# Router logits taken from the raw stream inside two projection loops, normed rows in natural order, page sums ahead of a wait

## The chip, the core and the metric

The kernel runs on one core of a Trainium2 chip. The metric is the device time of one execution in microseconds (us), from three runs of the kernel before. The core's engines run side by side, each through its own list of instructions: PE (TensorE, matrix products and transposes), DVE (VectorE), ACT (ScalarE), POOL (GpSimd) and SP (SyncE, which here only issues transfers). They wait for each other through semaphores; transfers (DMA) run in 16 engines of their own.

## What is computed

One inference step of a two-layer decoder, in float32, for 512 prompt rows and 8 decode rows of width 1024. Layer 0 mixes by a gated MLP, layer 1 by differential attention over keys and values that are projected once between the layers (the decode rows also over 32 cached pages of 128 rows). Each layer ends in a mixture of 16 experts in 4 groups, with two experts per row. Cut to the parts that the change touches:

```
def rms_norm(x, g):
    return x * rsqrt(mean(x * x, -1) + 1e-6) * g

def hierarchical_moe(h, w_rg, b_rg, w_re, b_re, w_gate, w_up, w_down):
    g_prob = softmax(h @ w_rg + b_rg)                 # 4 groups
    p_grp, grp = top_k(g_prob, 1)
    e_logits = (einsum('td,gde->tge', h, w_re) + b_re)[grp]   # 4 experts of that group
    e_val, e_idx = top_k(e_logits, 2)
    gate = softmax(e_val) * p_grp
    hid = silu(h @ w_gate[e]) * (h @ w_up[e])
    return sum(gate * (hid @ w_down[e]))

x = x + (u * spatial_gate(v)) @ w_gmlp_o                         # layer 0, "back" projection
x = x + hierarchical_moe(rms_norm(x, norm_ffn[0]), ...)
k, v, q = rms_norm(x, norm_kv) @ w_k, ... @ w_v, rms_norm(x, norm_mix[1]) @ w_q
x = x + rms_norm(attention(q, k, v), subln_gain) * c @ w_attn_o   # layer 1, output projection
x = x + hierarchical_moe(rms_norm(x, norm_ffn[1]), ...)
y = rms_norm(x, norm_final)
```

## The kernel before

Rows lie on the 128 partitions, in four prompt tiles and a fifth tile of 8 decode rows: `x[P, 5, 1024]`. Every engine's list is written out by hand, with semaphores between them; there is no scheduler, so the order of the code is the order on each engine.

Matrix products go in chunks of 128 output columns: `product` (L1040) multiplies a chunk of weights (128 x 1024) with the transposed activations (520 columns in two halves), each as three products of high and low parts, 48 matmuls. ACT makes the high parts (`high`), DVE the low parts (`low`, lines L1461 and, with a gain, L1464), one chunk ahead. The result comes out with features on partitions; ACT copies it (L824) and PE turns it back into rows (`turn_back`, four 128 x 128 transposes and one for the decode rows, L1061 and L1062), and DVE adds it to x (`add_chunk`, L1587 and L1589).

The stages in time: loads and the first norm; 48 chunks of the gated MLP's first product, with the gating on DVE and POOL; the gated output projection, 24 products in 8 output chunks; norm 1, router and experts of layer 0; norm 2 and 24 products for keys, values and queries; attention; the attention output projection, 8 products; norm 3, router and experts of layer 1; the last norm.

Norm 1 and norm 3 begin when the projection's last chunk has been added. `norm_v` and `norm_a` take the sums of squares (L749 on ACT, L1424 on DVE), the root and its reciprocal, then ACT writes the normed rows `xn` tile by tile (L757), with the 1024 features of a row reordered as 8 blocks of 128 (every eighth feature in a block). PE transposes each tile (`norm_t`, L1088), DVE multiplies the gain in (L1454), and PE takes the 20 router logits of the tile (`logits`, L1069, 8 matmuls a tile). When all five tiles are through, DVE adds the router's bias and goes through the routing (`first_max` begins at L1611). The normed rows are stored to `h_dram`; POOL gathers each expert's rows from it by indices (L630), and PE transposes these 128 rows in 8 blocks (`turn_rows`, L1200) ahead of the expert's products (L1212, L1235).

The router weights are loaded at the start by three of the small loads that ACT issues (L720), and ten DVE copies (L1490, L1492) put them in place. POOL does nothing until the gated MLP's gating (L603, then L609).

During the key, value and query products, DVE also sums the products of the query with 24 of the cached pages (`sum_page`, L1839); POOL makes these products (L677) two buffers ahead, and each waits for the sum that frees its buffer. DVE's list per chunk is: `low` of the next chunk, wait for PE's turn of the chunk before, its copies out of PSUM (L1855 to L1858), page sums.

## Time and profile before

| what | us |
| --- | --- |
| median of three runs | 1405.08 (1401.23 to 1406.29) |
| the profiled execution | 1404.25, its span 1402.4 |
| PE busy in it | 1167.4 (83%) |
| DVE busy | 775.4 (55%) |
| ACT busy | 594.3 (42%) |
| POOL busy | 236.6 (17%) |

The trace covers one execution. Times in it count from the span's start. "Granted clock" is the share of the full TensorE clock (2.4 GHz) that the chip granted in a stretch; its two levels are 1.2 and 2.4 GHz. Matmul durations in the trace overlap, so the distance between starts is what one costs. A transpose is a matmul in which the data to be turned is the weight that PE loads; an fp32 matmul appears as two records where the program has one, in some forms.

### The profile page before, as it was taken

Reading aid. Unit: us, or ns where it says so; the run is one execution under the profiler, and the core shown is the slowest. Engines: PE = TensorE matmul, PEld = TensorE weight load, DVE = VectorE, ACT = ScalarE, POOL = GpSimd, SP = SyncE. Lnnn points to the kernel's source line nnn. Section 1 sums busy time; section 2 is a strip of 40 time slices with the busy share of each in tenths; the row PEclk is TensorE's granted clock in tenths of the full one; section 3 lists DMA queues with packets and bytes.
Section 4 is the critical chain, followed back from the end, with each engine's and each line's share of the span. In section 5 each row is a group of like instructions: output and inputs, shape, how many; then the busy total and the mean of one; then the engine's idle time right before and its main releaser. Section 6 shows DMA issues by size and latency. Waiting matters only on the chain. (4 is left out here: it accounts for less than half of the span.)

```text
span 1402.4 us, 20417 instructions
## 1 busy us (share of the span) xinstructions
PE 1167.4 (83%) x7743; PEld 1012.8 (72%) x7743; DVE 775.4 (55%) x1262; ACT 594.3 (42%) x1147; POOL 236.6 (17%) x139
## 2 busy tenths in 40 slices
PE   1799999999899976799991798884797975899990
PEld 1799999999899976566661798883544975666660
DVE  2432336454512234677774547996867334677775
ACT  4545452323212243355534554332776252455542
POOL 0000007000000000242410005545200001133410
PEclk9899999999999985899995899996798985899995
DMA  8222232222222221599995026756267121599955
GB/s 245 75 91 79 71 105 91 76 76 91 94 91 91 91 92 60 182 369 352 358 336 204 31 93 213 252 193 239 74 231 250 61 83 49 208 367 350 368 193 202
DMA packets 108517, 237.66 MB, mean 169 GB/s; under 512 B 14342, under 2 KB 72990, under 8 KB 100238
## 3 DMA queue, kind: packets, MB, share of 16 engines
q1 hardware_dynamic: 86960, 209.99, 41.7%
q0 software_dynamic: 10352, 20.67, 4.1%
q10 hardware_dynamic: 11126, 5.93, 1.5%
q8 instruction: 52, 0.85, 0.2%
q14 instruction: 27, 0.22, 0.1%
HBM read 225.51 MB, written 27.56 MB: 180 GB/s over the span
## 5 line engine op out<-in xcount | busy, mean ns | idle before, releaser
L1050 PE MATMUL ps<-hT_parts,wh 128*128 128x260 f32 x1280 | 366.8, 287 | 0.0
L1050 PEld LDWEIGHTS ps<-hT_parts,wh 128*128 128x128 f32 x1280 | 246.7, 193 | 0.0
L1048 PE MATMUL ps<-x_parts,wh 128*128 128x260 f32 x768 | 222.1, 289 | 8.6 <-ACTq L770 7.9
L1049 PE MATMUL ps<-x_parts,ring_parts 128*128 128x260 f32 x768 | 217.9, 284 | 0.0
L1461 DVE TENSOR_TENSOR ring_parts<-ring,wh 128x1024 fp32r<-128x1024 f32 x80 | 100.4, 1257 | 212.2 <-ACT wh L731 206.9
L1048 PE MATMUL ps<-V_parts,wh 128*128 128x260 f32 x512 | 148.0, 289 | 7.7 <-DVE ring_parts L1461 7.5
L1048 PEld LDWEIGHTS ps<-x_parts,wh 128*128 128x128 f32 x768 | 146.1, 190 | 9.0 <-ACTq L770 8.0
L1049 PE MATMUL ps<-V_parts,ring_parts 128*128 128x260 f32 x512 | 146.5, 286 | 0.0
L1049 PEld LDWEIGHTS ps<-x_parts,ring_parts 128*128 128x128 f32 x768 | 146.0, 190 | 0.0
L1048 PE MATMUL ps<-U_parts,wh 128*128 128x260 f32 x384 | 114.0, 297 | 22.4 <-DVE ring_parts L1464 22.4
L851 ACT ACTIVATE V_parts<-ring 128x2048 fp32r<-128x2048 f32 x64 | 121.2, 1913 | 21.2 <-DMA ring<-in_w_e_up 20.0
L1235 PE MATMUL ps<-ring,U 128*128 128x512 f32 x256 | 115.3, 593 | 1.5 <-issue 1.5
L731 ACT ACTIVATE wh<-ring 128x1024 fp32r<-128x1024 f32 x80 | 83.9, 1050 | 75.0 <-PE ps L1050 75.0
L1049 PE MATMUL ps<-U_parts,ring_parts 128*128 128x260 f32 x384 | 111.8, 291 | 0.0
L1050 PE MATMUL ps<-U_parts,wh 128*128 128x260 f32 x384 | 109.7, 286 | 0.0
L1212 PE MATMUL ps<-V_parts,wh 128*128 128x512 f32 x256 | 103.6, 405 | 1.5 <-issue 1.4
L1048 PEld LDWEIGHTS ps<-V_parts,wh 128*128 128x128 f32 x512 | 98.5, 192 | 8.5 <-issue 8.2
L1464 DVE SCALAR_TENSOR_TENSOR ring_parts<-ring,gains,wh 128x128 fp32r<-128x128 f32 x192 | 83.2, 502 | 31.4 <-ACT wh L734 31.3
L1212 PE MATMUL ps<-V_parts 128*128 128x512 f32 x256 | 100.5, 393 | 0.0
L1049 PEld LDWEIGHTS ps<-V_parts,ring_parts 128*128 128x128 f32 x512 | 98.5, 192 | 0.0
L1048 PEld LDWEIGHTS ps<-U_parts,wh 128*128 128x128 f32 x384 | 75.9, 198 | 25.2 <-issue 22.1
L859 ACT ACTIVATE wh<-U 128x1024 fp32r<-128x1024 f32 x32 | 33.9, 1059 | 135.1 <-DVE U L1705 135.1
(271 smaller groups left out, 2244.0 us busy)
## 6 DMA issues: line engine op xcount, KB each, us to landing
ring<-in_w_e_gate SPq DMA_DIRECT2D x32, 1024.0 KB, 10.5
ring<-in_w_e_up SPq DMA_DIRECT2D x32, 1024.0 KB, 13.4
ring<-in_w_e_down SPq DMA_DIRECT2D x32, 1024.0 KB, 8.4
ring<-in_w_uv SPq DMA_DIRECT2D x24, 1024.0 KB, 5.6
ring<-in_cache_k SPq DMA_DIRECT2D x32, 512.0 KB, 4.4
ring<-in_cache_v SPq DMA_DIRECT2D x32, 512.0 KB, 5.9
ring<-in_w_gmlp_o SPq DMA_DIRECT2D x12, 1024.0 KB, 5.2
V<-pairs_dram SPq DMA_DIRECT2D x8, 1024.0 KB, 8.8
```

Of the source, the lines that this page charges most:

```text
L731: s.activation(wh[:, chunk % 2], w, ACT.Copy).then_inc(split_hi, 1)
L851: s.activation(gu_h[k % 2][:, :, m * DE:(m + 1) * DE], ringslot(b + m, (DC, DE)), ACT.Copy)\
L859: s.activation(wh[:, k % 2], xsT[:, k % 2], ACT.Copy).then_inc(moe_xh, 1)
L1048: pe.matmul(to, wh[:, chunk % 2, c, :], x_h, start=first and c == 0, stop=False)
L1049: pe.matmul(to, w[:, c, :], x_h, start=False, stop=False)
L1050: ins = pe.matmul(to, wh[:, chunk % 2, c, :], rhs_l(c, half), start=False, stop=last and c == DC - 1)
L1212: ins = pe.matmul(ps[0:SLOTS, 2 + q, :], x_[:, q, c, :], w_[:, c, :], start=c == 0 and w_ is gu_h[q] and x_ is wh, stop=c == DC - 1 and x_ ...
L1235: ins = pe.matmul(ps[0:SLOTS, 4 + 2 * q + half, :], hid[:, q, f, :], w[:, f, half * 512:(half + 1) * 512], start=f == 0, stop=f == 1)
L1461: e.tensor_tensor(low_parts(b, half), w, plain(wh[:, chunk % 2]), ALU.subtract).then_inc(split_lo, 1)
L1464: ins = e.scalar_tensor_tensor(low_parts(b, half)[:, c, :], w[:, c, :], gains[:, gain, c:c + 1], plain(wh[:, chunk % 2, c, :]), ALU.mult, ...
```

## The change

The router's logits are taken from x before the norm, since the norm's factor is one number per row: `logits = rstd * (x @ (gain * w)) + bias`. In both projection loops PE turns each finished 128-column chunk of x (`turn_x`), ACT copies it out (`x_evac`) and takes the chunk's part of the sums of squares (`x_squares`), and PE adds the chunk's part to the logits (`logits`). After the last chunk, `moe_norm_v` sums the squares' parts and makes the factor, and DVE applies factor and bias in one instruction a tile. ACT writes the normed rows after that, in their natural order of features (`xnat`), for the gather alone; PE then turns the gathered rows through a view that takes every eighth feature (`xs_turned`). The router weights are loaded by POOL after the first product, straight into place, with the norm's gain beside them, which DVE multiplies in. Both turned chunks now use one PSUM bank instead of two. In the key, value and query stage the page sums stand ahead of the wait for the turn.

```diff
         e0 = 5 * D
-        xs = take(U, e0, (2, DC, P))
+        xnat = take(U, 0, (5, D))
+        xs = take(U, e0, (2, D))
+        xs_turned = xs.rearrange("p k (f c) -> p k c f", c=DC)
         xsT = take(U, e0 + 2 * D, (2, DC, SLOTS))
...
+            g.wait_ge(mm, done(0))
+            g.dma_start(wgain[:, :, :], a["norm_ffn"].rearrange("l (c p) -> p l c", p=P),
+                        allow_slow_non_contiguous=True).then_inc(ld_r, 16)
+            for l in range(2):
+                g.dma_start(wr[:, l, :, 0:NEG], a["w_router_group"][l].rearrange("(c p) g -> p c g", p=P),
+                            allow_slow_non_contiguous=True).then_inc(ld_r, 16)
+                for q in range(NEG):
+                    g.dma_start(wr[:, l, :, NEG + 4 * q:NEG + 4 * q + 4],
+                                a["w_router_expert"][l, q].rearrange("(c p) e -> p c e", p=P),
+                                allow_slow_non_contiguous=True).then_inc(ld_r, 16)
             g.wait_ge(uv_ev, GC + 1)
...
-                    (wrg_st, a["w_router_group"].rearrange("l (p c) g -> p l (c g)", c=DC)),
-                    (wre_st[:, 0], a["w_router_expert"][0].rearrange("g (p c) e -> p g (c e)", c=DC)),
-                    (wre_st[:, 1], a["w_router_expert"][1].rearrange("g (p c) e -> p g (c e)", c=DC)),
                     (rbias[:, :, 0:NEG], bcast_rows(a["b_router_group"], "l g -> (l g)", P, 2)),
...
+            def x_evac(layer, n):
+
+                to = (xT_go, xT_ao)[layer]
+                s.wait_ge(back_xt, DC * layer + n + 1)
+                if n >= 2:
+                    s.wait_ge(moe_lg, DC * layer + n - 1)
+                s.activation(to[:, n % 2, 0:SEQ], ps[:, 5, :], ACT.Copy)
+                s.activation(to[:, n % 2, SEQ:T], ps[:, 6, 256:256 + NB], ACT.Copy).then_inc(back_xe, 1)
+
+            def x_squares(layer, n):
+
+                s.wait_ge(back_add, DC * layer + n + 1)
+                s.wait_ge(back_sq, DC * layer + n)
+                for t in range(3 if n == DC - 1 else 0, 5):
+                    r = rows_of(t)
+                    ins = s.activation((sq_go, sq_ao)[layer][0:r, t, :], x[0:r, t, n * P:(n + 1) * P], ACT.Square,
+                                       accum_out=ss8s[layer][0:r, t, n:n + 1])
+                ins.then_inc(back_sq, 1)
+
+            def moe_norm_a(layer):
+
+                s.wait_ge(norm_var, 2 * layer + 2)
+                s.activation(root[:, 0:5], ss[:, :], ACT.Sqrt).then_inc(norm_root, 1)
+                if layer == 1:
+                    s.wait_ge(rows_out, 16 * NT)
+                s.wait_ge(norm_rs, 2 * layer + 2)
+                for t in range(5):
+                    r = rows_of(t)
+                    s.activation(xnat[0:r, t, :], x[0:r, t, :], ACT.Copy, scale=rstd[0:r, t:t + 1]).then_inc(norm_xn, 1)
+
             for m in range(2, 3 * DC):
                 if m + 1 < 3 * DC:
                     high(GOC + m + 1, GO0 + (m + 1) // 6 * 3 + (m + 1) % 3, (m + 1) // 3 % 2)
+                if m == 3 * DC - 2:
+                    s.activation(root[:, 8:9], ones[:, 0:1], ACT.Sqrt)
                 if m % 3 == 2:
+                    if m >= 5:
+                        x_evac(0, m // 3 - 1)
+                        x_squares(0, m // 3 - 1)
                     copy_out(GOC + m, m // 3, 0)
+            x_evac(0, DC - 1)
+            x_squares(0, DC - 1)
...
-            norm_a(1, lambda e, t: e.wait_ge(back_add, DC) if t == 0 else None)
+            moe_norm_a(0)
...
             for n in range(DC):
                 if n + 1 < DC:
                     high(AOC + n + 1, AO0 + (n + 1) // 2, (n + 1) % 2)
+                if n >= 2:
+                    x_evac(1, n - 2)
+                    x_squares(1, n - 2)
                 copy_out(AOC + n, n, DC)
-            s.wait_ge(rows_out, 16 * NT)
-            norm_a(3, lambda e, t: e.wait_ge(back_add, 2 * DC) if t == 0 else None)
+                if n == DC - 2:
+                    s.activation(root[:, 8:9], ones[:, 0:1], ACT.Sqrt)
+            x_evac(1, DC - 2)
+            x_squares(1, DC - 2)
+            x_evac(1, DC - 1)
+            x_squares(1, DC - 1)
+            moe_norm_a(1)
...
+            def product(chunk, pair, w, rhs_h, rhs_l, i=0, first=True, last=True, part=None):
+
+
+                if part != 1:
+                    pe.wait_ge(split_lo, i * 12 + (chunk + 1))
+                for c in range(DC) if part is None else range(part * DC // 2, (part + 1) * DC // 2):
                     for half in range(2):
                         to = ps[:, 2 * pair + half, 0:HALF]
...
             def turn_back(n, before):
 
                 pe.wait_ge(back_cp, before + n + 1)
-                if n >= 2:
-                    pe.wait_ge(back_add, before + n - 1)
-                turn(vtmp[:, n % 2, :], 4 + n % 2, 6 + n % 2).then_inc(back_tp, 1)
+                if n >= 1:
+                    pe.wait_ge(back_xe, before + n)
+                turn(vtmp[:, n % 2, :], 4, 6).then_inc(back_tp, 1)
+
+            def turn_x(n, layer):
+
+                pe.wait_ge(back_add, DC * layer + n + 1)
+                if n >= 1:
+                    pe.wait_ge(back_xe, DC * layer + n)
+                for t in range(NT):
+                    pe.transpose(ps[:, 5, t * P:(t + 1) * P], x[:, t, n * P:(n + 1) * P], ident)
+                pe.transpose(ps[:, 6, 256:256 + NB], x[0:NB, NT, n * P:(n + 1) * P], ident[0:NB, 0:NB])\
+                    .then_inc(back_xt, 1)
+
+            def logits(n, layer):
+
+                if n == 0:
+                    pe.wait_ge(prep_r, 1)
+                pe.wait_ge(back_xe, DC * layer + n + 1)
+                for t in (0, 1, 2, 4, 3):
+                    ins = pe.matmul(ps[0:rows_of(t), 7, t * 20:(t + 1) * 20], (xT_go, xT_ao)[layer][:, n % 2, cols_of(t)],
+                                    wr[:, layer, n, :], start=n == 0 and t == 0, stop=n == DC - 1 and t == 3)
+                ins.then_inc(moe_lg, 1)
...
-                if n >= 1:
-                    turn_back(n - 1, 0)
+                    if n >= 1:
+                        (turn_back, turn_x, logits)[kb](n - 1, 0)
             turn_back(DC - 1, 0)
+            turn_x(DC - 1, 0)
+            logits(DC - 1, 0)
...
                     for c in range(DC):
                         ins = pe.transpose(ps[:, c // 4, (c % 4) * SLOTS:(c % 4 + 1) * SLOTS],
-                                           xs[0:SLOTS, k % 2, c, :], ident[0:SLOTS, 0:SLOTS])
+                                           xs_turned[0:SLOTS, k % 2, c, :], ident[0:SLOTS, 0:SLOTS])
...
-            norm_t(1, 9, 0)
-            pe.wait_ge(norm_ev, 18)
             moe_t(0)
-            norm_t(2, 18)
+            norm_t(2, 9)
...
             for n in range(DC):
                 if n >= 2:
                     pe.wait_ge(back_cp, DC + n - 1)
-                product(AOC + n, n % 2, low_parts(AO0 + n // 2, n % 2), of(oh), of(hT_parts))
+                product(AOC + n, n % 2, low_parts(AO0 + n // 2, n % 2), of(oh), of(hT_parts), part=0)
+                if n >= 2:
+                    logits(n - 2, 1)
                 if n >= 1:
                     turn_back(n - 1, DC)
+                product(AOC + n, n % 2, low_parts(AO0 + n // 2, n % 2), of(oh), of(hT_parts), part=1)
+                if n >= 1:
+                    turn_x(n - 1, 1)
+            logits(DC - 2, 1)
             turn_back(DC - 1, DC)
-            norm_t(3, 27, 1)
-            pe.wait_ge(norm_ev, 36)
+            turn_x(DC - 1, 1)
+            logits(DC - 1, 1)
             moe_t(1)
...
-            for layer in range(2):
-                e.tensor_copy(wr[:, layer, :, 0:NEG], wrg_st[:, layer, :].rearrange("p (c g) -> p c g", c=DC))
-                for q in range(NEG):
-                    e.tensor_copy(wr[:, layer, :, NEG + 4 * q:NEG + 4 * q + 4],
-                                  wre_st[:, layer, q, :].rearrange("p (c k) -> p c k", c=DC))
...
+                if c == 2:
+                    e.wait_ge(ld_r, 16 * N_ROUTER)
+                    e.tensor_tensor(wr[:, :, :, :].rearrange("p l c k -> p (l c) k"),
+                                    wr[:, :, :, :].rearrange("p l c k -> p (l c) k"),
+                                    wgain[:, :, :].rearrange("p l c -> p (l c)").unsqueeze(2)
+                                    .broadcast_to([P, 2 * DC, 20]), ALU.mult).then_inc(prep_r, 1)
...
-            def add_chunk(n, q):
-
-                e.tensor_tensor(x[:, 0:NT, n], x[:, 0:NT, n], ps[:, 4 + q, :].rearrange("p (t f) -> p t f", t=NT),
+            def add_chunk(n):
+
+                e.tensor_tensor(x[:, 0:NT, n], x[:, 0:NT, n], ps[:, 4, :].rearrange("p (t f) -> p t f", t=NT),
                                 ALU.add)
-                e.tensor_tensor(x[0:NB, NT, n], x[0:NB, NT, n], ps[0:NB, 6 + q, 0:P], ALU.add)\
+                e.tensor_tensor(x[0:NB, NT, n], x[0:NB, NT, n], ps[0:NB, 6, 0:P], ALU.add)\
                     .then_inc(back_add, 1)
+
+            def moe_norm_v(layer):
+
+                last = slice((DC - 1) * P, D)
+                e.wait_ge(back_add, DC * (layer + 1))
+                for t in range(3):
+                    ins = e.tensor_tensor_reduce((sq_go, sq_ao)[layer][:, 5 + t, :], x[:, t, last], x[:, t, last], 1.0, 0.0,
+                                                 ALU.mult, ALU.add, ss8s[layer][:, t, DC - 1:DC])
+                link(e, ins)
+                e.wait_ge(back_sq, DC * (layer + 1))
+                link(e, e.tensor_reduce(ss[:, :], ss8s[layer], AX_X, ALU.add))
+                e.tensor_scalar(ss[:, :], ss[:, :], 1.0 / D, EPS, ALU.mult, ALU.add).then_inc(norm_var, 1)
+                e.wait_ge(norm_root, 2 * layer + 2)
+                link(e, e.reciprocal(rstd[:, :], root[:, 0:5]))
+                e.sem_inc(norm_rs, 1)
...
-                if m % 3 == 2 and m > 2:
+                if m % 3 == 1 and m > 2:
                     back_chunk(m // 3 - 1, 0)
...
-                e.wait_ge(moe_lg, layer + 1)
-                e.tensor_tensor(L[:, 0:NT, :], ps[:, 5, 0:NT * 20].rearrange("p (t k) -> p t k", t=NT),
-                                rbias[:, layer, :].unsqueeze(1).broadcast_to([P, NT, 20]), ALU.add)
-                link(e, e.tensor_tensor(L[0:NB, NT, :], ps[0:NB, 5, NT * 20:5 * 20], rbias[0:NB, layer, :], ALU.add))
+                e.wait_ge(moe_lg, DC * (layer + 1))
+                for t in range(5):
+                    r = rows_of(t)
+                    ins = e.scalar_tensor_tensor(L[0:r, t, :], ps[0:r, 7, t * 20:(t + 1) * 20], rstd[0:r, t:t + 1],
+                                                 rbias[0:r, layer, :], ALU.mult, ALU.add)
+                link(e, ins)
+                if layer == 0:
+                    e.wait_ge(gate_out, 16)
...
                 n = m - 1
+                for page in range(early_pages(n), early_pages(n + 1)):
+                    sum_page(page)
                 kind, h = divmod(n, DC)
                 e.wait_ge(kvq_tp, n + 1)
                 if kind == 1 and h >= 2:
...
                 e.tensor_copy(tok8[:, (2, 0, 1)[kind], h * P:(h + 1) * P], ps[0:NB, 6 + n % 2, 0:P])\
                     .then_inc(kvq_ev, 1)
-                for page in range(early_pages(n), early_pages(n + 1)):
-                    sum_page(page)
             e.wait_ge(kvq_ev, 3 * DC)
...
             back_chunk(DC - 1, DC)
-            e.wait_ge(rows_out, 16 * NT)
-            norm_v(3, lambda q, t: q.wait_ge(back_add, 2 * DC), [3], [hT])
+            moe_norm_v(1)
             moe_v(1)
```

On PE, from the end of layer 0's output projection to the first matmul of the routing, before (the last chunk turned back, then norm 1's transposes and logits by tile; `K` holds the identity, `U` the normed rows):

```order
L1061 MATMUL ps<-K,vtmp 128x128 x4
L1062 MATMUL ps<-K,vtmp 8x128
L1088 MATMUL ps<-K,U 128x128 x16
L1069 MATMUL ps<-wr,hT 128x20 x8
L1088 MATMUL ps<-K,U 128x128 x8
L1069 MATMUL ps<-wr,hT 128x20 x8
L1088 MATMUL ps<-K,U 128x128 x8
L1069 MATMUL ps<-wr,hT 128x20 x8
L1081 MATMUL ps<-K,U 128x8 x8
L1069 MATMUL ps<-wr,hT 128x20 x8
L1069 MATMUL ps<-wr,hT 8x20 x8
L1183 MATMUL ps<-V,K 128x96
```

and after, from the last matmul of the projection (`hT` now holds the turned chunks of x):

```order
L1111 MATMUL ps<-U_parts,wh 128x260
L1215 MATMUL ps<-wr,hT 128x20 x3
L1215 MATMUL ps<-wr,hT 8x20
L1215 MATMUL ps<-wr,hT 128x20
L1123 MATMUL ps<-K,vtmp 128x128 x4
L1124 MATMUL ps<-K,vtmp 8x128
L1205 MATMUL ps<-K,x 128x128 x4
L1206 MATMUL ps<-K,x 128x8
L1215 MATMUL ps<-wr,hT 128x20 x3
L1215 MATMUL ps<-wr,hT 8x20
L1215 MATMUL ps<-wr,hT 128x20
L1254 MATMUL ps<-V,K 128x96
```

The transposes of normed tiles and their logits are gone; a turn of x and five logit matmuls stand there for the last chunk, and the same pair stands between the products for each chunk before it.

On DVE, one stretch of the key, value and query stage, before (`low` of the next chunk, copies, sums):

```order
L1464 SCALAR_TENSOR_TENSOR ring_parts<-ring,gains,wh 128x128 x8
L1855 COPY U<-ps 128x512
L1858 COPY U<-ps 8x128
L1839 TENSOR_REDUCE V<-V 128x16 x2
L1464 SCALAR_TENSOR_TENSOR ring_parts<-ring,gains,wh 128x128 x8
```

and after:

```order
L1536 SCALAR_TENSOR_TENSOR ring_parts<-ring,gains,wh 128x128 x8
L1932 TENSOR_REDUCE V<-V 128x16 x2
L1950 COPY U<-ps 128x512
L1953 COPY U<-ps 8x128
L1536 SCALAR_TENSOR_TENSOR ring_parts<-ring,gains,wh 128x128 x8
```

The two page sums moved from behind the copies of a chunk to ahead of them, and so ahead of the wait for PE's turn.

## Rows read from the trace of the kernel before

**Rows 1.** Busy times by stretch: us, then PE, PEld, DVE, ACT, POOL, clock, DMA.

```profile
400.00:511.00 111.00, 111.00 (x932) 110.87 (x931) 27.29 (x30) 20.98 (x23) 0.00 (x0) 1.00 0.28 96
511.00:543.00 32.00, 23.63 (x130) 22.53 (x129) 10.32 (x22) 17.03 (x15) 1.80 (x1) 0.59 0.27 100
572.00:738.00 166.00, 162.39 (x659) 111.32 (x657) 125.81 (x127) 85.87 (x92) 51.48 (x28) 0.99 0.87 325
860.00:960.00 100.00, 83.04 (x630) 79.87 (x629) 85.25 (x135) 30.87 (x93) 51.98 (x21) 0.93 0.61 207
```

**Rows 2.** Timeline of the start (start, duration, engine, line, operation).

```profile
7.93 3.77 ACTq L720 DMA_DIRECT2D V<-in_w_router_expert  x2
...
44.88 0.42 DVE L1492 COPY wr<-V 128x32 f32<-128x32 f32 x4
...
46.36 0.58 PE L1048 MATMUL ps<-x_parts,wh 128*128 128x260 f32 x1 [7.88 <-ACTq L770]
```

**Rows 3.** POOL's groups by form: count, busy us, mean ns of one, idle before.

```profile
L630 POOL DMA_INDIRECT U<-h_dram,idx_i x32 | 60.6, 1892 | 109.5 <-PE ps L1200 68.2 <-DVE idx_i L1678 37.2 <-issue 4.1
...
L615 POOL DMA_DIRECT2D x<-in_x_prompt x4 | 2.2, 549 | 137.0 <-PE ps L1155 137.0
```

**Rows 4.** Timelines of ACT and POOL at three places.

```profile
55.17 0.60 ACT L788 ACTIVATE vtmp<-ps 128x520 f32<-128x520 f32 x1 [4.84 <-PE ps L1050]
...
208.32 22.41 POOL L609 TENSOR_TENSOR V<-V,gss 128x512 f32<-128x512 f32 x18 [6.35 <-DVE gss L1528]
...
559.90 2.19 POOL L630 DMA_INDIRECT U<-h_dram,idx_i  x1 [18.64 <-DVE idx_i L1678]
```

**Rows 5.** The page's DMA queues: packets, MB, share of 16 engines' span.

```profile
q10 hardware_dynamic: 11126, 5.93, 1.5%
```

**Rows 6.** Timelines of PE, ACT and DVE, norm 1 and router.

```profile
511.14 0.60 PE L1061 MATMUL ps<-K,vtmp 128*128 128x128 f32 x4
...
518.71 10.43 ACT L757 ACTIVATE U<-x,rstd 128x1024 f32<-128x1024 f32 x5 [0.26 <-DVE rstd L1430]
...
524.72 3.44 PE L1069 MATMUL ps<-wr,hT 128*128 128x20 f32 x16
...
543.75 0.17 DVE L1611 TENSOR_REDUCE V<-V 128x5 f32<-128x20 f32 x1
```

**Rows 7.** Timelines of DVE and POOL in the key, value and query stage.

```profile
897.07 0.69 DVE L1855 COPY U<-ps 128x512 f32<-128x512 f32 x1 [0.27 <-PE ps L1062]
...
907.56 2.17 DVE L1464 SCALAR_TENSOR_TENSOR ring_parts<-ring,gains,wh 128x128 fp32r<-128x128 f32 x8
...
914.76 2.32 DVE L1839 TENSOR_REDUCE V<-V 128x16 f32<-128x1024 f32 x2
...
917.02 5.60 DVE L1464 SCALAR_TENSOR_TENSOR ring_parts<-ring,gains,wh 128x128 fp32r<-128x128 f32 x8
...
954.83 0.69 DVE L1857 COPY U<-ps 128x512 f32<-128x512 f32 x1 [6.32 <-PE ps L1062]
...
961.66 1.22 DVE L1839 TENSOR_REDUCE V<-V 128x16 f32<-128x1024 f32 x1 [1.08 <-POOL V L677]
...
916.11 4.78 POOL L677 TENSOR_TENSOR V<-ring,wT 128x1024 f32<-128x1024 f32 x2 [4.12 <-DVE V L1839]
```

**Rows 8.** Groups by form from 511 to 543 us, ACT: strided and contiguous.

```profile
L757 ACT ACTIVATE U<-x,rstd 128x1024 f32<-128x1024 f32 x4 | 8.4, 2164 | 0.3 <-DVE rstd L1430 0.3
...
L749 ACT ACTIVATE U<-x 128x1024 f32<-128x1024 f32 x2 | 2.1, 1048 | 1.8 <-DVE x L1589 1.8
```

**Rows 9.** Timelines of PE and DVE, norm 3 and router.

```profile
1140.63 0.60 PE L1061 MATMUL ps<-K,vtmp 128*128 128x128 f32 x4
...
1172.22 0.17 DVE L1611 TENSOR_REDUCE V<-V 128x5 f32<-128x20 f32 x1
```

**Rows 10.** Timeline of PE, two turns of gathered rows, one expert apart.

```profile
596.60 1.03 PE L1200 MATMUL ps<-K,U 128*128 128x128 f32 x8
...
606.61 1.03 PE L1200 MATMUL ps<-K,U 128*128 128x128 f32 x8
```

More of the change, by code:

```diff
@@ L620, in moe_rows @@
                 before = layer * NE
-                g.wait_ge(norm_ev, 18 + 18 * layer)
+                g.wait_ge(mm, done((AOC + DC if layer else KVQC) - 1))
                 g.memset(xs, 0.0).then_inc(moe_xs0, 1)
@@ L1039, in _ @@
         def _(pe):
-            def product(chunk, pair, w, rhs_h, rhs_l, i=0, first=True, last=True):
-                pe.wait_ge(split_lo, i * 12 + (chunk + 1))
-                for c in range(DC):
+            def product(chunk, pair, w, rhs_h, rhs_l, i=0, first=True, last=True, part=None):
+                if part != 1:
+                    pe.wait_ge(split_lo, i * 12 + (chunk + 1))
+                for c in range(DC) if part is None else range(part * DC // 2, (part + 1) * DC // 2):
                     for half in range(2):
@@ L1051, in product @@
                                         start=False, stop=last and c == DC - 1)
-                ins.then_inc(mm, 1)
+                if part != 0:
+                    ins.then_inc(mm, 1)
             def of(t):
@@ L1062, in turn, with norm_t @@
                 return pe.transpose(ps[0:NB, sbank, 0:P], src[:, SEQ:T], ident)
-            def norm_t(n, evs, layer=None):
-                def logits(t):
-                    pe.wait_ge(norm_ev, evs + min(2 * t + 2, 9))
-                    for c in range(DC):
-                        ins = pe.matmul(ps[0:rows_of(t), 5, t * 20:(t + 1) * 20], hT[:, c, cols_of(t)],
-                                        wr[:, layer, c, :], start=c == 0, stop=c == DC - 1)
-                    if t == NT:
-                        ins.then_inc(moe_lg, 1)
+            def norm_t(n, evs):
                 for t in range(5):
-                    if layer is not None and t >= 2:
-                        logits(t - 2)
                     pe.wait_ge(norm_xn, 5 * n + t + 1)
@@ L1090, in norm_t @@
                         ins.then_inc(norm_tp, 1)
-                if layer is not None:
-                    logits(NT - 1)
-                    logits(NT)
             pe.wait_ge(ld_c, 16)
@@ L1280, in moe_t @@
                                 ins = pe.matmul(ps[:, half, :], at_slot[0:rows_of(n), 0, n, :],
[L1281 to L1282 removed]
+                                                xnat[0:rows_of(n), n, half * 512:(half + 1) * 512], start=n == 0, stop=n == 4)
                         ins.then_inc(o["pe"], 1)
@@ L1425, in norm_v @@
                                            ALU.mult, ALU.add, ss[:, t:t + 1]).then_inc(norm_sq_v, 1)
-                e.wait_ge(norm_sq_a, sum(len(scalar_tiles(m)) for m in range(n + 1)))
-                e.wait_ge(norm_sq_v, sum(len(vector_tiles(m)) for m in range(n + 1)))
+                e.wait_ge(norm_sq_a, sum(len(scalar_tiles(m)) for m in range(0, n + 1, 2)))
+                e.wait_ge(norm_sq_v, sum(len(vector_tiles(m)) for m in range(0, n + 1, 2)))
                 e.tensor_scalar(ss[:, :], ss[:, :], 1.0 / D, EPS, ALU.mult, ALU.add).then_inc(norm_var, 1)
```

38 lines of the change are left out of this document (21 added, 17 removed).

## The prediction

> **What bounds the kernel now.** I read the page's span and tenths first (PE busy 83% of 1402.4 us), then the busy times by stage, then the timelines of the stages in which PE is not full. The reader should see four kinds of stage in [rows 1]. In the gated output projection (400 to 511 us) PE is busy for 111.00 of 111 us: any instruction added to PE there lengthens the kernel by itself. In 511 to 543 us, the norm and router ahead of layer 0's experts, PE's busy 23.63 us are at a mean granted clock of 0.59, close to the lower of the two levels (1.2 GHz), and everything waits on one chain. In the expert stage PE is busy for 162.39 of 166 us and the DMA share is 0.87: PE bounds it, DMA is close behind. In the second part of the key, value and query products (860 to 960 us) PE is idle for 17 us while DVE is busy for 85.25.
>
> The sum is made against the profiled execution: 1404.25 us, of which 1402.4 is span. It lies 0.83 below the median of 1405.08, so no correction is made.
>
> **The start: -4 us.** Three of the small loads leave ACT's queue (two of them take 3.77 us there) and DVE loses ten small copies, of which each of two groups of four takes 0.42 [rows 2]. Both stand ahead of work that PE's first product, at 46.36, waits for. A load that needs almost 2 us to issue looks like one held back by a full queue; then taking it out only shifts the wait to the next. So ACT gains between 0 and 5.7 us (three at that price), I take 3, and with the copies 4. Bounds: 0.8 to 6.5.
>
> **Eleven loads on POOL, beside product work: 0.** They fetch the router weights and gains in 2048 + 10 x 1024 = 12,288 pieces of 4 or 16 bytes, issued when the first product is done, by ACT's reading of it at 55.17 [rows 4]. POOL's next computing is at 208.32. That leaves 153 us, 12.5 ns a piece. No row shows such a load. The nearest: POOL's plain loads of 128 rows take 549 ns, 4.3 ns a row (53 us in all); its indirect loads of 128 rows take 1892 ns, 14.8 ns a row (182 us) [rows 3]. As for the transfer, queue q10, which carried the small loads of the start, took 1.5% of 16 engines' span for 11,126 packets [rows 5], 0.03 us of one engine each, so 12,288 take 23 us over 16 engines. I take the plain loads' row, since these are plain loads: hidden by POOL's idle time; without that cover see rival D. DVE's added multiply of the weights by the gain is one instruction of 320 elements a partition, in a stage where PE is the bound: 0.
>
> **Layer 0, projection loop and router: -13.6 us.** Added on PE per chunk: one turn of x (four transposes take 0.60 us, and the small fifth lies beside the fourth) and five logit matmuls. Eight of those, 16 records in the trace, took 3.44 us at about half clock, 0.215 a record [rows 6]; at the full clock half of that, so ten records take 1.08. Seven chunks lie in the full loop: 7 x 1.68 = +11.8. ACT's new copies (some 0.8 a chunk) and squares (five of some 0.45), estimates from its 0.60 for 520 columns at 55.17 [rows 4], fit beside the chunk's 14 us of PE, where ACT is busy for 20.98 of 111 us [rows 1]; so do DVE's.
>
> Taken away: from the last product's end (511.14) to the first router reduction (543.75) is 32.6 us [rows 6]. In it are five strided copies in 10.43 us, and after each PE's transposes and logits. The new tail, from the last product's end: logits of chunk 6 to 1.0, turn back to 1.7, add to 2.7, turn of x to 3.4, ACT's copy to 4.2, the last logits to 5.4; beside them the squares of chunk 7, sum, root and reciprocal to 6.2; five multiply-adds of some 0.18 to 7.2. That is 25.4 less, and with the loop -13.6. The normed rows are still needed for the gather, but ACT writes them beside the routing, contiguous, five of about 1.05 us [rows 8], to about 11.5. The indices took 16.2 us from the first reduction to POOL's first gather at 559.90 [rows 4], so they come at about 23: some 10 us are left for the stores, and nothing is late.
>
> **Page sums ahead of the wait: -12 us.** DVE's split of the next weights takes 2.17 us alone, and 5.60 when it meets POOL's two multiplies (4.78) [rows 7]. Before, the order is split, copies out of PSUM, page sums; the sums release POOL just as the next split begins. A chunk with two sums costs DVE 5.6 + 0.9 + 2.3 = 8.8 us, against 6.3 for PE (48 matmuls of 0.119, as 932 in 111 us in [rows 1], and a turn of 0.6). From the copy at 897.07 to that at 954.83 lie seven chunks, 8.25 us each. After the change the sums stand before the wait for PE's turn, so POOL multiplies while DVE waits: 2.17 + 2.3 + 0.9 = 5.4 us, plus what of POOL's 4.78 is left over, about 1.9 where two sums stand together. I expect 7.2 a chunk, over nine chunks -9.5. The last sums, one of which waited for POOL at 961.66, trail by less: -2.5. Bounds: 0, if DVE now waits for POOL's products before it copies and so holds PE's buffers, to -17, PE's idle time in the window [rows 1].
>
> **Layer 1, attention output and router: -12.3 us.** The same parts, in a loop of eight products: seven turns of x (0.6) and six logits (1.08) are 10.7. The chain from 1140.63 to 1172.22 [rows 9] is 31.6, the new tail about 8.6 (1.4 longer, as chunk 6's logits wait for ACT, which stands at the last chunk's copy): -23.0. Splitting each product in two halves issues the same matmuls.
>
> **The gathered rows in natural order: +21 us.** This part speaks against the change. PE turns eight blocks of 128 x 128 per expert, in 16 experts and 2 layers. Before, a block was 128 neighbouring elements of a row; now it is every eighth element, so PE loads them at a stride of 32 bytes. No row shows such a load. Before, the eight take 1.03 us, 0.13 each, and an expert takes 10.01 us [rows 10]. Bounds: 0, if the longer load stays under the matmul beside it; and by the nearest rows, ACT's pass over 128 x 1024 took 2164 ns with strided writing against 1048 contiguous [rows 8], 1.09 ns an element more: 0.14 us a block, 1.1 us an expert, 35 over 32. I take the strided row, less the third of it that the matmul beside it or the slack to DMA can absorb: 0.7 an expert, over the 30 that run at PE's pace +21.
>
> The Trainium skill ("SBUF — State Buffer", "Specifications (TRN2)", cachelines) says that SBUF wants two hits in each 16-byte line for its full bandwidth, and that each step to a new line pays. A stride of 32 bytes steps to a new line with every element, so the page speaks for the cost, without a size for PE. [Rows 8] agree for ACT; of a weight load no run here shows it.
>
> **Sum.** 1404.25 - 4 - 13.6 + 0 - 12 - 12.3 + 21 = 1383.35, so 1383.
>
> **Rivals.**
> A, the forecast (0.45): 1383, its own range 1375 to 1391.
> B, the strided load is hidden (0.30): for it speaks that weight loads overlap matmuls (busy 110.87 us beside a full PE in [rows 1]), against it that only 0.13 us per block are there to hide it. The 21 fall away: 1362.
> C, less comes free than I count (0.16): the strided load costs its upper bound (+35), or the page sums only move DVE's wait from one place to another (0 in place of -12). For it speaks that DVE is busy for 85 of 100 us in that window in whatever order. The one gives 1397, the other 1395: 1396.
> D, slower (0.09): POOL's pieces cost as much as a row of an indirect load. 182 us from 55 end at 237, 29 us after 208.32; the gating on POOL then holds the projection's input: 1383 + 29 = 1412. It turns slower than before at 14.2 ns a piece (12.5, and 21 us over 12,288). Against it: the plain loads' 549 ns for 128 rows. The Trainium skill ("SBUF — State Buffer", "SBUF: two separate sides") warns that loads issued from POOL need POOL to write their descriptors, and that DVE can lock it out meanwhile; no run here shows that of such loads yet, it would stretch the 53 us towards D and is one reason why D has a chance at all.
> That the change doesn't shorten the router's chain I count out: the transposes and 80 logit records after the norm are gone from PE's order.
>
> **How the numbers follow.** The likeliest is A, 1383. The range reaches past B, with as much again from the page sums and the start as their bounds allow (1352), and just over C (1398); D, and the outer ends of B and C, some 0.2, are left out. What a measurement of this kernel can tell from no change is about 0.5%, 7 us, so 1398 and 1412 are the limits. Faster: A, B and two thirds of C, 0.45 + 0.30 + 0.10 = 0.85. Same: the rest of C (0.06) and a milder D (0.02). Slower: the rest of D, 0.07.
>
> **What would show it.** The eight turns of gathered rows: 1.03 us if B is right, 1.7 to 2.1 if A is; the expert's pace 10.0 or 10.7. From the last product's end to the first router reduction: 7 and 9 us, not 32. The projection loops: 11 to 12 and 10 to 11 us longer, with PE still full. In the key, value and query stage the split beside POOL should fall from 5.60 towards 2.17, and the copies wait for PE's turn. POOL's last small load should be issued before 208 us, its first gating multiply no later than before. PE's first product near 42. The prediction is wrong if a new wait shows in the projection loops (PE for ACT's copy of x), or if POOL's small loads run into the gating.

## The result and the profile after

The changed kernel takes 1359.93 us (median of four runs, 1355.97 to 1361.17) against 1404.26 before; the ratio is 0.9681, with a 95% interval of 0.9654 to 0.9708. The profiled execution spans 1359.3 us, 43.1 less. The forecast of 1383 had the sign, but half of the size; rival B's 1362 was met.

The stages, by the starts of PE's rows in the two traces (us), with the part of the forecast's sum that belongs to each:

| stretch | before | after | difference | forecast |
| --- | --- | --- | --- | --- |
| start to the first product | 46.36 | 43.83 | -2.5 | -4 |
| to the last product of layer 0's output projection | 464.66 | 476.01 | +11.4 | +11.8 |
| to the first turn of gathered rows | 55.90 | 30.04 | -25.9 | -25.4 |
| to the last expert's last product | 167.33 | 165.57 | -1.8 | +10.5 |
| to the first key, value, query product | 49.22 | 49.32 | +0.1 | 0 |
| to the last of these | 170.50 | 156.87 | -13.6 | -9.5 |
| to the first attention output product | 135.74 | 134.01 | -1.7 | -2.5 |
| to the last of these | 50.80 | 63.63 | +12.8 | +10.7 |
| to the first turn of gathered rows | 55.26 | 33.14 | -22.1 | -23.0 |
| to the last expert's last product | 167.55 | 167.67 | +0.1 | +10.5 |
| to the end of the span | 39.08 | 39.21 | +0.1 | 0 |

(The forecast's -12 for the page sums is -9.5 for the chunks and -2.5 for the last sums, which trail into the stretch behind.) The two rows of the experts lie 12.3 and 10.4 us off their term, the key, value and query products 4.1, and all others within 2.1. The busy times of the same kinds of stretch as in [rows 1], of the kernel after (us, then PE, PEld, DVE, ACT, POOL, clock, DMA share, GB/s):

```profile
400.00:519.00 119.00, 119.00 (x992) 117.29 (x991) 25.54 (x29) 34.55 (x97) 0.00 (x0) 1.00 0.24 81
520.00:545.00 25.00, 9.52 (x55) 8.35 (x54) 14.88 (x61) 16.14 (x20) 3.76 (x2) 0.61 0.34 128
555.00:715.00 160.00, 158.98 (x651) 111.52 (x650) 125.50 (x126) 85.49 (x91) 46.59 (x27) 0.99 0.88 330
860.00:925.00 65.00, 58.35 (x481) 56.39 (x479) 61.23 (x102) 23.15 (x70) 38.30 (x16) 1.00 0.66 220
1068.00:1119.00 51.00, 51.00 (x426) 49.29 (x426) 11.90 (x19) 20.42 (x84) 0.00 (x0) 1.00 0.18 63
```

In both projection loops PE is full with the added turns and logits in it, and ACT, with copies and squares added, is busy for under half of them. The router's stretch now has 9.52 us of PE where [rows 1] have 23.63.

The start answers to [rows 2] (timeline: start, duration, engine, line):

```profile
4.18 3.92 ACTq L735 DMA_DIRECT2D rbias<-in_b_router_group  x1
...
10.39 4.64 ACTq L735 DMA_DIRECT2D w<-in_b_sgu  x1
...
18.20 1.28 ACT L764 ACT_TABLE_LOAD   x1 [18.04 <-issue]
...
43.83 0.58 PE L1109 MATMUL ps<-x_parts,wh 128*128 128x260 f32 x1 [7.04 <-ACTq L785]
```

The three loads that took 7.09 us to issue are gone, and two of those that remain now take 3.92 and 4.64 (2.20 and 0.61 before): the wait has moved to them, and ACT's first work came only 1.7 us earlier. With the copies' 0.84 that is the 2.5.

POOL's eleven loads, ahead of the gating of [rows 4]:

```profile
51.84 1.32 POOL L611 DMA_DIRECT2D wgain<-in_norm_ffn  x1 [51.38 <-PE ps L1111]
...
54.05 3.53 POOL L617 DMA_DIRECT2D wr<-in_w_router_expert  x4
...
58.42 3.53 POOL L617 DMA_DIRECT2D wr<-in_w_router_expert  x4
...
204.61 10.70 POOL L627 TENSOR_TENSOR V<-V,gss 128x512 f32<-128x512 f32 x8 [6.48 <-DVE gss L1595]
```

POOL has issued them by 62 us: 10.1 us for 12,288 pieces, 0.8 ns a piece, far below both ends that I had (4.3 and 14.8). POOL then idles until 197, and rival D had no ground.

The end of layer 0's output projection, which answers to [rows 6] (PE, ACT, DVE, POOL):

```profile
519.96 1.21 PE L1215 MATMUL ps<-wr,hT 128*128 128x20 f32 x10
521.01 0.63 PE L1123 MATMUL ps<-K,vtmp 128*128 128x128 f32 x4
...
522.72 0.66 PE L1205 MATMUL ps<-K,x 128*128 128x128 f32 x4 [0.97 <-DVE x L1662]
...
523.57 0.60 ACT L848 ACTIVATE hT<-ps 128x512 f32<-128x512 f32 x1 [2.81 <-PE ps L1206]
...
524.28 1.31 PE L1215 MATMUL ps<-wr,hT 128*128 128x20 f32 x10 [0.76 <-ACT hT L849]
...
526.12 0.81 DVE L1715 SCALAR_TENSOR_TENSOR V<-ps,rstd,rbias 128x20 f32<-128x20 f32 x5
526.97 0.17 DVE L1700 TENSOR_REDUCE V<-V 128x5 f32<-128x20 f32 x1
...
543.05 2.19 POOL L648 DMA_INDIRECT U<-h_dram,idx_i  x1 [21.06 <-DVE idx_i L1771]
```

From the last product's end (519.96) to the first router reduction (526.97) it is 7.0 us, where [rows 6] have 32.6; logits, turn, add, turn, copy, logits follow each other as forecast. The indices come 16.1 us later, as before, and the stores are in time.

The same place in layer 1, [rows 9] before:

```profile
1119.40 0.60 PE L1205 MATMUL ps<-K,x 128*128 128x128 f32 x4
...
1125.85 2.18 PE L1215 MATMUL ps<-wr,U 128*128 128x20 f32 x10 [0.75 <-ACT U L849]
...
1128.99 0.18 DVE L1700 TENSOR_REDUCE V<-V 128x5 f32<-128x20 f32 x1
```

Here it is 9.6 us against 8.6 forecast: the last logits take 2.18 us instead of 1.31. The granted clock is 0.50 from 1123.7 to 1128.1, after PE's short waits for DVE and ACT, and the turn of x there takes 1.12 us instead of 0.66.

The key, value and query stage, which answers to [rows 7] (DVE, POOL, then PE's wait):

```profile
869.09 3.81 DVE L1536 SCALAR_TENSOR_TENSOR ring_parts<-ring,gains,wh 128x128 fp32r<-128x128 f32 x8
872.83 2.33 DVE L1932 TENSOR_REDUCE V<-V 128x16 f32<-128x1024 f32 x2
875.08 0.67 DVE L1950 COPY U<-ps 128x512 f32<-128x512 f32 x1
...
868.51 2.40 POOL L695 TENSOR_TENSOR V<-ring,V 128x1024 f32<-128x1024 f32 x1 [3.00 <-DVE V L1932]
874.18 2.40 POOL L695 TENSOR_TENSOR V<-ring,V 128x1024 f32<-128x1024 f32 x1 [3.26 <-DVE V L1932]
...
880.85 0.36 PE L1109 MATMUL ps<-U_parts,wh 128*128 128x260 f32 x1 [0.66 <-DVE ring_parts L1536]
```

The split still meets POOL, but more evenly. Of the 13 splits in the chunks with page sums, seven took 5.6 us before and three 2.17; now all take 3.7 to 5.2, and the 24 of the stage add up to 79.4 us where they took 83.2. PE's waits for it fall from 22.4 us in all to 15.2 (7.9 of these before the first product, in both kernels). The copies, forecast to wait for PE's turn, don't wait in those chunks until the last of them: DVE comes to them after the turn.

The waits are only 7.2 of the 13.6 us. The rest is PE's own time for the same matmuls (the stage before, one chunk of it, and the stage after):

```profile
783.50:954.00 170.50, 156.03 (x1230) 153.34 (x1231) 116.65 (x240) 65.41 (x199) 58.63 (x23) 0.95 0.49 161
881.90:890.50 8.60, 8.07 (x53) 7.81 (x54) 8.60 (x13) 3.05 (x10) 4.77 (x2) 0.80 0.48 153
```

```profile
764.80:921.70 156.90, 149.62 (x1230) 147.22 (x1231) 115.14 (x242) 65.32 (x199) 55.66 (x24) 0.99 0.52 175
```

PE is busy for 149.62 us in place of 156.03, at a granted clock of 0.99 in place of 0.95. Before, the clock fell to its lower level right behind four of the five waits of 2.4 to 2.6 us, as in the chunk at 881.90 (0.80 on average); behind the waits of the changed kernel, 0.64 to 1.62 us after the first, it didn't fall.

The turns of gathered rows, [rows 10] before (PE's timeline, then the weight loads of the stretch 555 to 715 us: busy, mean ns):

```profile
579.85 1.04 PE L1271 MATMUL ps<-K,U 128*128 128x128 f32 x8
...
589.87 1.04 PE L1271 MATMUL ps<-K,U 128*128 128x128 f32 x8
```

```profile
L1271 PEld LDWEIGHTS ps<-K,U 128*128 128x128 f32 x114 | 15.0, 190 | 1.1
...
L1292 PEld LDWEIGHTS ps<-K,vtmp 128*128 128x128 f32 x32 | 4.1, 140 | 9.6 <-issue 5.3 <-DVE vtmp L1805 4.3
```

The load at a stride of 32 bytes does take longer, 190 ns where contiguous loads in the row below take 140, but the eight turns take 1.04 us where they took 1.03, and an expert 10.02 where it took 10.01.

### The profile page after: what moved, and what is told of

It is laid out like the page before. It is cut to its first block, busy times and chain, and to the rows that moved or that the text cites. A ratio compares the mean times of both kernels' runs of the same rounds, so it can differ in the third digit from the quotient of the medians.

```text
span 1359.3 us, 20623 instructions
## 1 busy us (share of the span) xinstructions
PE 1152.8 (85%) x7743; PEld 994.8 (73%) x7743; DVE 757.5 (56%) x1249; ACT 608.4 (45%) x1317; POOL 238.3 (18%) x150
## 4 chain that ended last, share of the span: by engine, by line
PE 70%; DVE 11%; DMA 7%; ACT 6%; issue 3%; ACTq 1%; POOL 1%; SPq 0%; DVEq 0%; POOLq 0%
PE ps L1109 14%; PE ps L1111 13%; PE ps L1110 13%; PE ps L1283 10%; PE ps L1306 7%; DMA ring<-in_w_e_up 3%; DVE ring_parts L1536 3%; DMA V<-pairs_dram 2%; PE ps L1271 2%; PE ps L1177 2%; ACT U L772 1%; PE ps L1414 1%; PE ps L1215 1%; DMA U<-h_dram,idx_i 1%; ACT wh L749 1%
## 5 line engine op out<-in xcount | busy, mean ns | idle before, releaser
L1111 PEld LDWEIGHTS ps<-hT_parts,wh 128*128 128x128 f32 x1280 | 243.6, 190 | 0.0
L1109 PE MATMUL ps<-U_parts,wh 128*128 128x260 f32 x384 | 111.0, 289 | 15.2 <-DVE ring_parts L1536 15.2
L1111 PE MATMUL ps<-U_parts,wh 128*128 128x260 f32 x384 | 109.5, 285 | 0.0
L1110 PE MATMUL ps<-U_parts,ring_parts 128*128 128x260 f32 x384 | 108.9, 284 | 0.0
L1536 DVE SCALAR_TENSOR_TENSOR ring_parts<-ring,gains,wh 128x128 fp32r<-128x128 f32 x192 | 79.4, 483 | 33.4 <-ACT wh L749 33.1
L1109 PEld LDWEIGHTS ps<-U_parts,wh 128*128 128x128 f32 x384 | 72.9, 190 | 17.7 <-issue 11.4
## 6 DMA issues: line engine op xcount, KB each, us to landing
ring<-in_w_e_gate SPq DMA_DIRECT2D x32, 1024.0 KB, 10.1
```

What stands on the lines that cost most here:

```text
L1109: pe.matmul(to, wh[:, chunk % 2, c, :], x_h, start=first and c == 0, stop=False)
L1110: pe.matmul(to, w[:, c, :], x_h, start=False, stop=False)
L1111: ins = pe.matmul(to, wh[:, chunk % 2, c, :], rhs_l(c, half), start=False, stop=last and c == DC - 1)
L1536: ins = e.scalar_tensor_tensor(low_parts(b, half)[:, c, :], w[:, c, :], gains[:, gain, c:c + 1], plain(wh[:, chunk % 2, c, :]), ALU.mult, ...
```

## The experiments

Medians, and ratios to the kernel before with 95% intervals. The theory that fell (1) is the forecast's step: PE pays for strided loads. Its rivals: (2) the longer load lies under the matmul beside it; (3) PE pays, but the stage has slack that swallows it.

**Rows in blocks again, `e1_blocks`.**

```diff
-        xs_turned = xs.rearrange("p k (f c) -> p k c f", c=DC)
+        xs_turned = xs.rearrange("p k (c f) -> p k c f", c=DC)
...
-                    s.activation(xnat[0:r, t, :], x[0:r, t, :], ACT.Copy, ...)
+                    s.activation(xn[0:r, t], x[0:r, t, :].rearrange("p (f c) -> p c f", c=DC), ACT.Copy, ...)
```

> The changed kernel with the normed rows written in blocks again (ACT's copies strided, the turns of the gathered rows contiguous). Theory 1, the step of the forecast (PE pays about 0.7 us an expert for loads at a stride of 32 bytes): about 21 us less, 1339. Theory 2 (the load is longer, 190 against 140 ns, but lies under the matmul beside it): 1360 within 3 us; ACT's five copies take 10.4 us again in place of 5.3, beside a routing of 16, so they cost nothing or a few us. Theory 3 (PE does pay, but the expert stage isn't bound by PE, so a wait takes it up): 1360 too, but with shorter turns in the trace.

Measured: 1358.77 us, 0.9668 (0.9636 to 0.9699), the same as the changed kernel; its loads are back at 140 ns and the time doesn't move. Theory 1 is out. ACT's strided copies are hidden as well.

**Strides by themselves, `e4_strides`.**

```diff
                 product(KVQC + n, ...)
+                if n == 4:
+                    xf = x[:, 0:4, :].rearrange("p t d -> p (t d)")
+                    view = lambda j, s: xf[:, j // s * s * P:(j // s + 1) * s * P].rearrange("p (f c) -> p c f", c=s)[:, j % s, :]
+                    for j in range(32):
+                        pe.transpose(ps[:, 7, 256:384], view(j, 1), ident)
...
+                        pe.transpose(ps[:, 7, 256:384], view(j, 16), ident)
```

> The changed kernel with 160 extra transposes of 128 x 128 in the key, value and query stage, after the fifth product, whose results nobody reads: 32 each whose source is contiguous and at strides of 2, 4, 8 and 16 elements. Theory 1: the distance between starts grows with the stride, from 0.109 us to 0.2 or more at stride 8. Theories 2: 0.109 us at every stride up to 8, with a longer load beside it; the kernel is 160 x 0.109 = 17.4 us longer.

Measured (by line: count, duration in ns min/median/max, first and last start in us; L1395 is contiguous, then strides 2, 4, 8 and 16):

```profile
L1395 PEld LDWEIGHTS ps<-K,x x32: 139/140/144, 799.4 to 802.8; 128*128 128x128 f32 x32
L1395 PE MATMUL ps<-K,x x32: 272/273/273, 799.5 to 802.9; 128*128 128x128 f32 x32
```

```profile
L1397 PEld LDWEIGHTS ps<-K,x x32: 196/209/209, 802.9 to 806.6; 128*128 128x128 f32 x32
L1397 PE MATMUL ps<-K,x x32: 281/283/283, 803.0 to 806.7; 128*128 128x128 f32 x32
```

```profile
L1399 PEld LDWEIGHTS ps<-K,x x32: 211/212/214, 806.7 to 810.5; 128*128 128x128 f32 x32
L1399 PE MATMUL ps<-K,x x32: 284/284/287, 806.8 to 810.6; 128*128 128x128 f32 x32
```

```profile
L1401 PEld LDWEIGHTS ps<-K,x x32: 191/193/202, 810.6 to 814.0; 128*128 128x128 f32 x32
L1401 PE MATMUL ps<-K,x x32: 274/275/277, 810.7 to 814.2; 128*128 128x128 f32 x32
```

```profile
L1403 PEld LDWEIGHTS ps<-K,x x32: 193/196/196, 814.2 to 817.7; 128*128 128x128 f32 x32
L1403 PE MATMUL ps<-K,x x32: 274/277/277, 814.3 to 817.8; 128*128 128x128 f32 x32
```

From the matmuls' first starts, 32 of them apart: 3.5 us, 3.8, 3.9 and 3.6, and 3.5 over the last 31. So 0.109 us each when contiguous and 0.112 at stride 8: 0.003 x 8 x 32, under 1 us for the whole kernel, where I had 21. The load grows by 53 to 72 ns, the distance by 3 to 12. The 160 turns made the one run 1378.46 us, 18.5 more; the sum here is 18.3.

**Each turn twice, `e9_double_turns`.**

```diff
                    for c in range(DC):
                        ins = pe.transpose(..., xs_turned[0:SLOTS, k % 2, c, :], ...)
+                    for c in range(DC):
+                        ins = pe.transpose(..., xs_turned[0:SLOTS, k % 2, c, :], ...)
```

> The changed kernel with each expert's eight strided turns done twice. If PE bounds the expert stage and a strided turn costs 0.11 us of PE: 32 x 0.9 = 29 us more, 1389. If the stage had slack that would have hidden a dearer load anyway: under 10 us more.

Measured: 1381.48 us, 0.9826 (0.9784 to 0.9868), 21.6 more. In PE's timeline the experts' pace is 10.91 us, 0.89 more than 10.02, the full price of eight turns:

```profile
582.96 1.04 PE L1271 MATMUL ps<-K,U 128*128 128x128 f32 x8
583.84 1.06 PE L1274 MATMUL ps<-K,U 128*128 128x128 f32 x8
...
593.87 1.04 PE L1271 MATMUL ps<-K,U 128*128 128x128 f32 x8
```

The stages grow by 11.1 and 10.5 us, three quarters of 16 x 0.89. So there is some slack in a stage as a whole, but a strided load that cost 0.7 us an expert would have shown for some three quarters: theory 3 is out as the whole account, and 2 holds.

**Page sums back, `e2_sums_back`, and page sums alone, `e3_before_sums`.** The same move of three lines, undone in the changed kernel and done alone in the one before:

```diff
                 n = m - 1
+                for page in range(early_pages(n), early_pages(n + 1)):
+                    sum_page(page)
...
                     .then_inc(kvq_ev, 1)
-                for page in range(early_pages(n), early_pages(n + 1)):
-                    sum_page(page)
```

> The changed kernel with the page sums behind the copies again. If the 13.6 us that the key, value and query stage became shorter come from the place of the sums: 1360 + 13 = 1373. If they come from anything else (the state in which the stage is entered, fewer transfers): 1360.

> The kernel before with the page sums ahead of the wait, and nothing else of the change. By the place of the sums alone: 1404 - 13 = 1391. If the gain needs the rest of the change: 1404.

Measured: 1379.11 us, 0.982 (0.9784 to 0.9856), and 1387.19, 0.9855 (0.9807 to 0.9903). The sums' place is worth 19 us in both: more than the 13.6 of their stage. By PE's rows the products take 171.02 us in the one and 157.17 in the other (170.50 and 156.87 in the two kernels), and the stretch from there to the attention output 136.31 and 131.17. So some 14 us come from the stage and up to 5 from the attention behind it. The latter are the trailing sums, which the forecast had at 2.5. DVE's first work for the attention of the decode rows, with the sums back and then in the changed kernel:

```profile
946.17 1.20 DVE L1957 TENSOR_TENSOR V<-U 8x1024 f32<-8x1024 f32 x1
```

```profile
926.47 1.21 DVE L1957 TENSOR_TENSOR V<-U 8x1024 f32<-8x1024 f32 x1
```

The last product starts at 937.34 and 921.64, so this work follows it by 8.8 us in the one and 4.8 in the other. PE's second and third waits for DVE behind it are shorter by the same 4 us (6.02 to 3.48, and 6.90 to 5.46). The clock is part of the stage's gain in both pairs: PE is busy there for 156.2 us at 0.95 with the sums back, and for 150.2 at 0.99 with the sums alone moved.

**The copies on ACT, `e5_copies_act`.**

```diff
+            def kvq_out(n):
...
+                    s.activation(vtok[:, :, h * P:(h + 1) * P], src, ACT.Copy)
...
-                    e.tensor_copy(vtok[:, :, h * P:(h + 1) * P], src)
```

> The changed kernel with the copies out of PSUM of the key, value and query stage on ACT instead of DVE (0.95 us a chunk). If DVE's own time (3.8 for the split beside POOL, 2.3 for two sums, 0.95 for the copies) still bounds the chunks in which PE waits, the stage falls by about 7 us: 1353. If it is the exclusion of DVE's split and POOL's multiplies (2.2 + 4.8 us in a chunk of two pages, against 6.3 for PE) that bounds them, the freed time only makes them meet sooner: 1358 to 1361.

Measured: 1361.37 us, 0.9687 (0.9648 to 0.9726): no gain. With the copies gone, DVE's split meets POOL sooner (timelines of DVE and POOL):

```profile
901.12 5.96 DVE L1554 SCALAR_TENSOR_TENSOR ring_parts<-ring,gains,wh 128x128 fp32r<-128x128 f32 x8
...
900.55 4.80 POOL L695 TENSOR_TENSOR V<-ring,V 128x1024 f32<-128x1024 f32 x2 [3.34 <-DVE V L1950]
```

In this stretch one of the eight instructions of the split lasts 2.48 us, until POOL's multiply ends, where it takes 0.34 otherwise. PE's waits for the split in the later chunks are as in the changed kernel (0.66 and 1.62 us), with 0.95 us a chunk less work on DVE; the stage took 159.98 us, 3.1 more, with a wait of 2.77 at the first split beside POOL. So DVE's own work doesn't bound these chunks; that the split's being held up by POOL does is the account left, and these runs don't show it apart from others.

**More pages early, `e6_early28`.**

```diff
-EARLY = 24
+EARLY = 28
```

> The changed kernel with 28 instead of 24 page sums inside the key, value and query stage. If the place ahead of the wait left room there, the four pages are cheaper there than in the attention stage: 1354 to 1358. If the exclusion of DVE's split and POOL's multiplies already fills the chunks (1.6 pages x 2.4 + 2.2 = 6.0 of 6.3 us; with 1.87 pages 6.7), the stage grows by about 6 us and the attention loses about as much: 1358 to 1364.

Measured: 1359.98 us, 0.9692 (0.965 to 0.9734), with runs from 1353.61 to 1364.94. In the profiled run the products take 164.20 us (+7.3) and the stretch behind 124.72 (-9.3): moved, not saved, as far as the runs can tell.

**Logits twice, `e8_logits_twice`.**

```diff
+                if n >= 1:
+                    for t in (0, 1, 2, 4, 3):
+                        pe.matmul(ps[0:rows_of(t), 7, 128 + t * 20:128 + (t + 1) * 20],
+                                  (xT_go, xT_ao)[layer][:, n % 2, cols_of(t)], wr[:, layer, n, :], start=False, stop=False)
```

> The changed kernel with the five logit matmuls of each chunk but the first done twice, the second time into columns that nobody reads. If the loops are longer by PE's own time (1.05 us for five): 14 x 1.05 = 15 us more, 1375. If the 12.6 and 12.8 us of the two loops are waits for ACT's copy of x: within 4 us of 1360.

Measured: 1379.22 us, 0.9808 (0.9767 to 0.9849), 19 more. The loops grow by 6.9 and 4.5 us, for five doubled sets each: the pause in the products that holds a set goes from 1.17 to 2.31 us in layer 0 and from 1.67 to 2.81 in layer 1, 1.14 more each time, and the rest, +1.2 and -1.2, lies ahead of the first doubled set. The two tails, where two sets each stand at a lower clock (0.69 and 0.62 on average), grow by 4.1 and 4.2. The loops' price is PE's own time.

**A version that beats both, `e7_natural_norms`.** If PE turns strided rows for nothing, the other two norms needn't write theirs in blocks either.

```diff
-                        s.activation(xn[0:r, t], x[0:r, t, :].rearrange("p (f c) -> p c f", c=DC), ACT.Copy,
+                        s.activation(xnat[0:r, t, :], x[0:r, t, :], ACT.Copy,
...
+            xn_turned = xnat.rearrange("p t (f c) -> p t c f", c=DC)
...
-                                               xn[:, t, 4 * half + c, :], ident)
+                                               xn_turned[:, t, 4 * half + c, :], ident)
```

> The changed kernel with the first norm and the norm ahead of keys, values and queries in natural order too: ACT writes those normed rows contiguously (1.05 us a tile in place of 2.08) and PE turns them at a stride of 8. If a strided load costs PE nothing, as the runs so far say, ACT is no longer late for PE: about 2.5 us less at the start (PE at half clock, 1.75 us a tile, is next) and 4 us less ahead of the key, value and query products (DVE's 1.4 us a tile is next): 1353. If the stride costs PE at half clock or beside DVE's reads what ACT gains: 1360.

Measured: 1352.98 us (1350.45 to 1354.02), 0.9625 (0.9606 to 0.9644), 7 us below the changed kernel, and the intervals don't meet. ACT's five copies take 5.31 us in both norms, where the changed kernel has 10.39 and 10.35:

```profile
24.30 5.31 ACT L772 ACTIVATE U<-x,rstd 128x1024 f32<-128x1024 f32 x5 [0.26 <-DVE rstd L1506]
...
745.34 5.31 ACT L772 ACTIVATE U<-x,rstd 128x1024 f32<-128x1024 f32 x5 [0.26 <-DVE rstd L1506]
```

The first product starts at 40.55 us (43.83), and 3.3 us of the gain are there; the stretch to the key, value and query products is 45.32 (49.32).

## Why the prediction was wrong

The direction was right; the time fell by 44 us, more than twice the 21 forecast, because of one step.

- **"The gathered rows in natural order: +21 us" failed.** It took ACT's strided pass as the nearest row, and a third off it for cover. The e4 run shows what PE does: the load grows by 53 ns, and of that 3 reach the distance between turns; e1 and e9 show the same in the whole kernel, from both sides. The row was also misread: the prediction speaks of strided writing, but the pass of [rows 8] reads at a stride of 8 elements (L757) and writes contiguously. In the rows of before the bound at 0 had more for it than I gave it: loads of 193 ns stand beside a PE that is full at 0.119 us a matmul (the two rows below), so a load longer than the distance was already hidden there. That was rival B, at 0.30. The Trainium skill's rule ("SBUF — State Buffer", "Specifications (TRN2)", cachelines) agrees in that the loads at strides 8 and 16, with a new line for every element, are longer (193 and 196 against 140 ns). It doesn't explain the rest: a stride of 2 elements has two hits in each line, which by the rule is full bandwidth, and takes 209.

```profile
L1050 PE MATMUL ps<-hT_parts,wh 128*128 128x260 f32 x1280 | 366.8, 287 | 0.0
L1050 PEld LDWEIGHTS ps<-hT_parts,wh 128*128 128x128 f32 x1280 | 246.7, 193 | 0.0
```

- **The routers' chains** were forecast as -25.4 and -23.0 and measure -25.9 and -22.1; the loops, +11.8 and +10.7, measure +12.5 and +12.8 (the +11.4 of the table is for a stretch that also holds the gated MLP's first product, 1.15 us shorter now). That +11.8 came close is in part luck: it counts chunk 6's logits in the loop and again in the tail, and it leaves out that a seventh turn back now stands inside each loop. In layer 1 the loop's pace went from 6.30 to 8.18 us a chunk, 1.88 and not 1.68 for a turn and five logits. The e8 run confirms that this is PE's own time.
- **The page sums**, -9.5 in their stage and -2.5 behind it, measure -13.6 and, by e2 and e3, up to -5: about 19 in all. The e2 and e3 runs show that their place does it. The forecast had only part of how it does. That DVE would wait for PE's turn while POOL multiplies was wrong, and the splits lose only 3.8 us in all. What falls is PE's long waits, by 7.2 us, and with them the stretches at the lower clock, 6.4 us of PE's time, for which the sum has no term. The e5 run speaks against DVE's own work as the bound.
- **The start**, -4, gave -2.5: the issue time of the loads taken out moved to others.
- **POOL's loads** cost nothing, as forecast, but neither bound held: 0.8 ns a piece. The trap of DVE holding up loads issued from POOL ("SBUF — State Buffer", "SBUF: two separate sides" in the Trainium skill) did not show, but was hardly tested: the eight expert loads took 0.9 us each, and DVE was busy for only 2.68 of those 10.11 us.

The parts other than the first add up to -41.9 forecast (1383.35 without its +21 is 1362.35, against a profiled 1404.25), and the span fell by 43.1. Part of that nearness is errors that cancel, as the loop of layer 0 and the page sums show.

## What to carry to other kernels

A cost that no row shows should be priced by the engine that pays it: ACT's pass over strided data says little of a PE weight load, which grew by 53 ns here and lengthened the distance between turns by 3. Where PE turns the data anyway, a permutation of its columns is better put there than on ACT, which paid double for the same one (2.08 against 1.05 us a tile). A chain at the end of a loop can be worth taking apart even where it puts more work on the full engine: 25 us in the loops bought 48 of the chains. Much of what went from the chains is PE's own work at the lower clock (23.63 us busy at 0.59 in [rows 1], 9.52 at 0.61 after), which the loops hold at the full clock (1.00 in both). And a wait costs more than its length where the clock falls behind it, as in the key, value and query stage.

## What the runs showed of the hardware

A weight load of 128 x 128 in fp32 takes 140 ns contiguous, 209 and 212 ns at strides of 2 and 4 elements, and 193 and 196 at 8 and 16: the larger strides are the cheaper ones, which I had not expected and can't explain. The distance between turns is 109 ns contiguous and 112 to 121 at these strides. Small plain loads from POOL took 0.9 us to issue for 1024 pieces of 16 bytes and 1.32 for 2048 of 4 bytes, where [rows 3] have 0.55 us for 128 rows. By these three (an estimate) a load costs some 0.5 us and 0.4 ns a piece. In the key, value and query stage an instruction of DVE's split that takes 0.34 us lasted up to 2.48 us beside a multiply of POOL, to within 0.2 us of that multiply's end.
